# Latent attention's heads, norms, rotation and transposes moved between the columns of the input projection

## The chip, the cores and the metric

One core of one Trainium2 chip runs the whole program. The time is device microseconds of one execution; a kernel's time is the median of its runs. Everything is float32.

## What is computed

Two layers of a hybrid block over 256 latent tokens and 256 context tokens (D = 1024). A layer has modulation by a condition vector, a norm, one input projection, four branches (mLSTM, latent attention, pooling, short convolution), a gated merge with an output projection, and a mixture of 64 experts (top 6) with a shared expert. The part that the change moves is the projection of latent attention:

```python
cq, ckv, kr = split(h @ w_in[mla columns], [256, 384])
kv = (rms_norm(ckv, g_ckv) @ w_ukv).reshape(.., 4 heads, 64 + 64)   # k_nope, v
k  = rms_norm(concat([k_nope, k_rope]), g_kn)      # rotated for the latent tokens
q  = rms_norm((rms_norm(cq, g_cq) @ w_uq).reshape(.., 4 heads, 96), g_qn)   # rotated too
y  = softmax(q k^T / sqrt(96)) v                   # per head, blocks of 128 queries
mod = silu(c) @ w_mod + b_mod                      # both conditions, 6 * 1024 columns a layer
```

Layer 0 has queries for all 512 tokens; layer 1 only for the 256 latent ones, so there the columns of the projection that no context token needs are 256 wide instead of 512.

## The kernel before

Every engine runs a program written out by hand; semaphores join them, and nothing is reordered. Per layer the stages are `norm`, `input_projection`, `mlstm`, `latent_attention`, `merge`, `output_projection`, a second norm, router, experts and `combine`.

**Weights.** They stream through `ring`, four slots of 24 KB per partition, issued in order by the SP queue. `unit_order` lists the units (modulation pieces of 768 columns, 4 pieces of `w_in`, 8 of the gates, 2 of `w_out`, the shared expert, 64 experts), and `ring_places` gives each the slot whose holder is given up first; `slot_free` waits for the last use of that holder. Slot 1 holds the third piece of `w_in` together with `w_uq`, `w_ukv` and the pool weights (`IN_AUX`) until latent attention has used them.

**Input projection** (L677). 19 chunks of 128 columns, each 8 steps over K, go to banks 0 to 3 in turn: a matmul in float32 is two instructions, so a chunk has 16. VectorE copies the even chunks out (L1204), ScalarE the odd ones (L1807), and chunk n waits for the copy of chunk n - 4. The 16 gate columns and the 32 rotary key columns (L683) follow chunk 0. Chunks 1, 2 and 0 are the latent columns (`C_CQ`, `C_CQ + 1`, `C_CKV`), so they are there early. VectorE also does the forget gates, the pooling (after chunk 8), the convolution (after chunk 12) and, from chunk 14 on, `gate_levels` and the running maxima of the mLSTM gates, whose rows TensorE spreads over the partitions between half chunks (L713).

**Latent attention** (PE L798 to L877, DVE L1425 to L1511, ACT L1868 to L1914). After the mLSTM: VectorE squares the latent columns and applies their gains; TensorE sums the squares by a product with ones (L807, L808); ScalarE takes roots. Then four tiles of 128 tokens one after the other: TensorE makes the heads (L817 queries, L818 keys and values), ScalarE evicts them with their scale (L1882 to L1886), VectorE squares, reduces, normalises, applies gains and, for the two latent tiles, rotates (L1447 to L1470), TensorE transposes (L829), and VectorE (L1473) and ScalarE (L1894) copy the transposes out. In layer 0 the modulation of the pieces still missing (`later_modulation`, L607; 24 products, 48 instructions) fills TensorE's waits: eight pieces in the mLSTM, five here. Then 16 pairs (layer 1: 8) of a query tile and a head run in a pipeline of one: scores (L847), maximum (L1505), exponential (L1904), transposes (L857), copy (L1488), weighted values (L864).

```python
def later_modulation(i, k0, k1):
    ...
    last = modulation_unit(bank[7][:, 0:256], n, k0, k1)
```

Of the kernel before, what the change touches and what calls it, by code (L numbers as in the profile page):

```python
# [26 lines left out]
P = 128  # L27
# [16 lines left out]
NT = 4  # L44
# [13 lines left out]
WSLOTS = 4  # L58
WLEN = 6144
# [40 lines left out]
EARLY_MOD = 3  # L100
LATER_MOD = tuple((0, u) for u in range(EARLY_MOD, 8)) + tuple((1, u) for u in range(8))
# [12 lines left out]
def ring_places():  # L114
# [3 lines left out]
    for layer in range(DEPTH):  # L118
        given[layer * UNITS + U_IN + IN_AUX] = given[layer * UNITS + U_GATE] - 0.5
# [68 lines left out]
def build(nc, x, c, ctx_in, c_ctx, w_mod, b_mod, g_mix, g_ffn, w_in, ml_gate_bias, ml_head_gain, mla_g_cq,  # L188
# [3 lines left out]
    with ExitStack() as stack:  # L192
# [77 lines left out]
        qT_a = B[:, 0:2048].rearrange("p (h t) -> p h t", h=4)  # L270
        kT_a = B[:, 2048:4096].rearrange("p (h t) -> p h t", h=4)
        v_a = B[:, 4096:5120].rearrange("p (t h e) -> p t h e", t=4, h=4)
        pa = B[:, 5120:6144].rearrange("p (n k) -> p n k", n=2)
        paT = B[:, 6144:7168].rearrange("p (n k) -> p n k", n=2)
        qk_t = A[:, 0:768].rearrange("p (n h e) -> p n h e", n=2, h=4)
        qk_s = A[:, 1024:1792].rearrange("p (n h e) -> p n h e", n=2, h=4)
        qk_r = A[:, 1792:2304].rearrange("p (n h e) -> p n h e", n=2, h=4)[:, :, :, 0:ROPE]
        y_a = A[:, 2560:2816]
        sq_c = Y[:, 2:4, :]
        sq_kv = B[:, 0:512]  # L280
# [174 lines left out]

        def mod_rows(i):

            return Y[0:66, 2 if i < 8 else 3, 0:256]
# [18 lines left out]
        def _(sp):  # L477
            def unit_used(layer, u):
# [3 lines left out]
                if u < U_GATE:  # L482
                    return (win_p.at(layer, 5), win_p.at(layer, 11), qk_p.at(layer, 4), win_p.at(layer, 19))[u - U_IN]
# [8 lines left out]
            def slot_free(n):  # L492
                m = PRIOR[n]
                if m is not None:
# [95 lines left out]
        def _(pe):  # L590
# [33 lines left out]
            def later_modulation(i, k0, k1):  # L624
# [7 lines left out]
                last = modulation_unit(bank[7][:, 0:256], n, k0, k1)  # L632
# [3 lines left out]
            def later_turn(i):  # L636

                pe.wait_ge(fillr_ok, i + 1)
                for q in range(2):
                    last = nc.tensor.transpose(bank[7][:, q * P:q * P + 66], mod_rows(i)[:, q * P:(q + 1) * P],  # L640
# [21 lines left out]
            def input_projection(layer):  # L662
                base = layer * UNITS
                unit = -1
                for n, (_, u, col, ctx_too) in enumerate(IN_CHUNKS):
# [26 lines left out]
                    if n == 10:  # L692
                        gate_sums(layer)
                    if n == 12:
# [20 lines left out]
            def pool_branch(layer):  # L715
                size = TOUT[layer] * P
                w = w_slot(layer * UNITS + U_IN + IN_AUX)[:, 3328:3456].rearrange("p (g n) -> p g n", g=2)
                pe.wait_ge(*pool_in.at(layer, 1))
                for c in range(2):
                    for a in range(2):  # L720
                        q = slice(a * 64, a * 64 + 64)
                        last = mm(bank[6 + c][q, 0:size], w[q, c, :], pT[q, C_POOL + c, 0:size], start=True, stop=True)
# [75 lines left out]
            def latent_attention(layer):  # L798
# [1366 lines left out]
```

## Time and profile before

| | us |
|---|---|
| median of 3 runs (2685.13 to 2687.38) | 2685.84 |
| the profiled execution | 2687.72 |
| its span, first to last instruction | 2685.9 |
| TensorE busy | 2184.9 (81%) |
| VectorE / ScalarE / GpSimd busy | 655.9 / 362.2 / 384.5 |
| mean granted TensorE clock | 0.878 |
| HBM over the span | 232 GB/s |

Busy shares are means over stages with different limits, so what the change is worth is read from its own stages: which wait ends last there. The clock is given as a share of 2.4 GHz; 0.50 is 1.2 GHz.

### The profile page before, as it was taken

The numbers are of one execution on the slowest core, as the hardware profiler recorded it, in microseconds if no ns is written. First come the engines' busy times: TensorE is split into PE (matmuls) and PEld (weight loads), VectorE is DVE, ScalarE is ACT, GpSimd is POOL, SyncE is SP. The second block draws the span as 40 slices with busy tenths as digits, with TensorE's granted clock in tenths as the row PEclk, the third lists the DMA queues.
The fourth block names the chain that finished last, engine by engine and source line by source line (L and its number), as shares of the span: only waits on it lengthen the run. The fifth ranks groups of instructions, "written<-read, shape, count | busy, mean of one in ns | idle before, by whom it ended". The sixth has DMA issues, their size and how long they took to land.

```text
span 2685.9 us, 27601 instructions
## 1 busy us (share of the span) xinstructions
PE 2184.9 (81%) x10759; PEld 1248.9 (46%) x10759; DVE 655.9 (24%) x1512; ACT 362.2 (13%) x877; POOL 384.5 (14%) x319
## 2 busy tenths in 40 slices
PE   4997677999997798888888939748998788887874
PEld 1444434444335344444444516426875444544542
DVE  2045442111115211111111132542223211111111
ACT  1001221000001011111111111121110111111110
POOL 0000000000001322222222210000000332332331
PEclk8999786999986899989989969756998898899997
DMA  9116660221212189999999852110443599999995
GB/s 350 47 47 227 220 226 0 78 78 67 94 47 111 67 313 383 354 360 358 358 356 361 330 204 79 40 39 1 157 161 127 211 396 384 377 393 385 376 384 181
DMA packets 198061, 585.91 MB, mean 218 GB/s; under 512 B 29018, under 2 KB 36008, under 8 KB 197548
## 3 DMA queue, kind: packets, MB, share of 16 engines
q1 hardware_dynamic: 162720, 531.92, 51.7%
q0 software_dynamic: 32480, 41.99, 6.4%
q10 hardware_dynamic: 2732, 10.23, 1.0%
q8 instruction: 88, 1.44, 0.2%
q14 instruction: 41, 0.34, 0.0%
HBM read 577.39 MB, written 46.04 MB: 232 GB/s over the span
## 4 chain that ended last, share of the span: by engine, by line
PE 57%; DMA 28%; DVE 9%; issue 2%; SPq 2%; ACT 1%; POOL 0%; POOLq 0%; DVEq 0%; ACTq 0%
DMA ring<-in_moe_w 23%; PE bank L896 12%; PE bank L677 8%; PE bank L1012 7%; PE bank L1007 4%; PE bank L926 3%; PE bank L900 3%; PE bank L1035 3%; DMA f_rows<-A 2%; PE bank L607 2%; PE bank L1030 2%; PE bank L999 1%; DMA ring<-in_w_mod 1%; PE bank L864 1%; SPq L499 1%
## 5 line engine op out<-in xcount | busy, mean ns | idle before, releaser
L1012 PE MATMUL bank<-ring,B 128*64 128x256 f32 x3488 | 468.2, 429 | 150.8 <-DMA ring<-in_moe_w 150.0
L1012 PEld LDWEIGHTS bank<-ring,B 128*64 128x64 f32 x3488 | 272.4, 155 | 322.4 <-DMA ring<-in_moe_w 169.2
L896 PE MATMUL bank<-hT,ring 128*128 128x512 f32 (+1 forms) x1024 | 345.7, 491 | 9.2 <-DVE A L1513 9.2
L2057 POOL DMA_INDIRECT f_rows<-A x128 | 203.2, 1587 | 815.1 <-DMA f_rows<-A 506.9
L896 PEld LDWEIGHTS bank<-hT,ring 128*128 128x128 f32 x1024 | 197.1, 193 | 147.3 <-issue 133.3
L1657 DVE TENSOR_TENSOR B<-bank,B 128x128 f32<-128x128 f32 (+1 forms) x128 | 39.8, 311 | 792.7 <-ACT B L1957 792.7
L677 PE MATMUL bank<-hT,ring 128*128 128x512 f32 (+1 forms) x608 | 218.3, 515 | 2.3 <-DVE hT L1190 2.3
L1035 PE MATMUL bank<-ring,B 128*64 128x256 f32 x1744 | 212.2, 385 | 1.0 <-ACT B L1965 1.0
L2087 POOL DMA_DIRECT2D h_rows<-B x6 | 3.2, 541 | 1330.5 <-ACT B L1949 1330.5
L1007 PE MATMUL bank<-ring,B 128*128 128x512 f32 x304 | 146.2, 637 | 23.6 <-DMA ring<-in_moe_w 22.5
L677 PEld LDWEIGHTS bank<-hT,ring 128*128 128x128 f32 x608 | 114.7, 190 | 101.6 <-issue 93.3
L1035 PEld LDWEIGHTS bank<-ring,B 128*64 128x64 f32 x1744 | 115.7, 136 | 61.6 <-ACT B L1965 1.3
L2051 POOL DMA_INDIRECT B<-h_rows,A x128 | 133.4, 1042 | 75.1 <-issue 37.6
L1957 ACT ACTIVATE B<-bank 128x128 f32<-128x128 f32 (+1 forms) x128 | 37.6, 294 | 730.0 <-PE bank L1012 569.9
L999 PE MATMUL bank<-cst,B 128*128 128x128 f32 x588 | 103.8, 305 | 25.2 <-DMA B<-h_rows,A 25.2
L1519 DVE TENSOR_TENSOR A<-bank,A 128x512 f32<-128x512 f32 (+1 forms) x64 | 35.7, 558 | 347.8 <-PE bank L900 347.8
L999 PEld LDWEIGHTS bank<-cst,B 128*128 128x128 f32 x588 | 82.8, 209 | 77.0 <-issue 77.0
L1667 DVE TENSOR_SCALAR A<-bank,A 128x256 f32<-128x256 f32 (+1 forms) x128 | 67.0, 523 | 185.7 <-PE bank L1035 128.6
L1007 PEld LDWEIGHTS bank<-ring,B 128*128 128x128 f32 x304 | 60.5, 204 | 97.1 <-issue 72.5
L1969 ACT ACTIVATE A<-bank,A 128x256 f32<-128x256 f32 (+1 forms) x128 | 64.8, 506 | 219.3 <-PE bank L1035 150.4
L900 PE MATMUL bank<-Y,ring 128*128 128x512 f32 (+1 forms) x256 | 93.0, 486 | 0.0
L607 PE MATMUL bank<-ring,silu_c 128*2 128x256 f32 x768 | 72.5, 439 | 23.6 <-DVE mod L1149 9.5
(291 smaller groups left out, 1879.3 us busy)
## 6 DMA issues: line engine op xcount, KB each, us to landing
ring<-in_moe_w SPq DMA_DIRECT2D x384, 1024.0 KB
ring<-in_w_mod SPq DMA_DIRECT2D x16, 3072.0 KB
ring<-in_w_gate SPq DMA_DIRECT2D x16, 2048.0 KB
ring<-in_w_in SPq DMA_DIRECT2D x4, 3072.0 KB
ring<-in_w_branch SPq DMA_DIRECT2D x16, 512.0 KB
ring<-in_w_out SPq DMA_DIRECT2D x4, 2048.0 KB
ring<-in_moe_ws SPq DMA_DIRECT2D x6, 1024.0 KB
ring<-in_w_in SPq DMA_DIRECT2D x2, 2752.0 KB
```

Source lines behind the costliest of these rows:

```text
L607: last = mm(out[32 * g:32 * g + 2, :], silu_c[:, :, k], w[:, k, g * 256:(g + 1) * 256], start=(k == 0), stop=(k == KD - 1))
L677: last = mm(bank[n % 4][:, 0:size], w[:, k, col:col + P], hT[:, k, 0:size], start=(k == 0), stop=(k == KD - 1))
L896: last = mm(bank[c % 2][:, 0:size], wg[:, k, c * P:(c + 1) * P], hT[:, k, 0:size], start=(k == 0), stop=(k == KD - 1))
L900: last = mm(bank[2 + c % 2][:, 0:size], wb[:, k, c * P:(c + 1) * P], Y[:, j // 2 * 2 + k, 0:size], start=(k == 0), stop=(k == 1))
L926: last = mm(bank[e % 2][:, :], accT[:, k, t * P:(t + 1) * P], w[:, k, :], start=(k == 0), stop=(k == KD - 1))
L999: last = nc.tensor.transpose(to, rows, ident)
L1007: last = mm(bank[2][:, :].rearrange("p (i f) -> p i f", i=2), xT[:, k * P:(k + 1) * P], w13[:, :, k, :], start=(k == 0), stop=(k == KD - 1))
L1012: last = mm(bank[2][64 * j:64 * j + 64, 0:256].rearrange("p (i f) -> p i f", i=2), xT[:, at:at + 64], w13[:, :, k, j * P:(j + 1) * P], sta ...
L1035: last = mm(bank[4 + half][64 * g:64 * g + 64, 0:256], act_j, w2[:, j, at:at + 256], start=(j == 0), stop=(j == 1))
L1667: return v.tensor_scalar(ysb[:, slot, 0:n], bank[4][:, 0:n], by, None, ALU.mult)
L2051: pool.indirect_dma_start(out=xg[:, slot, 0:8 * CAPS[form]], out_offset=None, in_=rows_of(h2_rows, layer, form), in_offset=bass.IndirectOf ...
L2057: pool.indirect_dma_start(out=rows_of(f_rows[acc], layer, form), out_offset=bass.IndirectOffsetOnAxis(ap=rows, axis=0), in_=ysb[:, slot, 0 ...
```

## The change

1. `latent_sums`, `latent_qk` and `latent_turn` on TensorE, `latent_squares`, `latent_scales`, `latent_heads` and `latent_keys` on VectorE and `latent_sums`, `latent_heads` and `latent_queries` on ScalarE are called inside `input_projection`: the sums after chunk 4, tile t's heads after chunk 6 + 2t, its transposes two chunks later. `gate_levels` moves from chunk 14 to chunk 6, `gate_sums` from 10 to 5, the pool products from chunk 12 to 13.
2. What the tiles leave (`qT_a`, `kT_a`, `v_a`, `qk_t`) now lies in ring slot 3, as B is used by the mLSTM in between. That slot takes no unit but experts; all others have three slots.
3. The five modulation pieces of layer 0 run in the attention's pairs, three steps of K (18 instructions), three and two (12) per pair, between the transposes of the probabilities and the wait for their copy, in bank 0.

```diff
+LATENT_AT = (6, 8, 10, 12, 14)
 ...
     for n in order:
-        slot = min(range(WSLOTS), key=lambda i: -1 if held[i] is None else given[held[i]])
+        expert = n % UNITS >= U_EXP
+        if n % UNITS == U_EXP:
+            held[LATENT] = ("latent", n // UNITS)
+            given[held[LATENT]] = given[n - U_EXP + U_GATE]
+        free = [i for i in range(WSLOTS) if expert or i != LATENT]
+        slot = min(free, key=lambda i: -1 if held[i] is None else given[held[i]])
 ...
@@ TensorE, input_projection
-                    if n == 10:
+                    if n == 4:
+                        latent_sums(layer)
+                    if n == 5:
                         gate_sums(layer)
-                    if n == 12:
+                    if n in LATENT_AT[1:]:
+                        latent_turn(layer, LATENT_AT.index(n) - 1)
+                    if n in LATENT_AT[:4]:
+                        latent_qk(layer, LATENT_AT.index(n))
+                    if n == 13:
                         pool_branch(layer)
@@ gate_spread
-                    pe.wait_ge(*pool_y.at(layer, 2))
+                    pe.wait_ge(*kT_ok.at(layer, NT))
+                    pe.wait_ge(*qT_ok.at(layer, TOUT[layer]))
@@ attention, weighted_values
+                    if layer == 0 and n >= 3 and n % 3 == 0:
+                        later_turn(7 + n // 3)
                     pe.wait_ge(*ae_ok.at(layer, n + 1))
 ...
                     last.then_inc(at_p.sem, 1)
+                    if layer == 0 and n < 15:
+                        later_modulation(8 + n // 3, n % 3 * 3, min(n % 3 * 3 + 3, KD))
                     pe.wait_ge(*at_ok.at(layer, n + 1))
@@ VectorE, input_projection
                     if n == 2:
+                        dve.wait_ge(*win_v.at(layer, 2))
+                        dve.wait_ge(*win_a_ok.at(layer, 1))
+                        latent_squares(layer)
                         gate_values(layer)
                     elif n == 4:
                         forget_values(layer)
+                        latent_scales(layer)
+                    elif n == 6:
+                        gate_levels(layer)
+                        latent_heads(layer, 0)
                     elif n == 8:
+                        latent_keys(layer, 0)
+                        latent_heads(layer, 1)
 ...
                         pool_branch(layer)
+                    elif n == 10:
+                        latent_keys(layer, 1)
+                        latent_heads(layer, 2)
                     elif n == 12:
+                        latent_keys(layer, 2)
+                        latent_heads(layer, 3)
 ...
                         conv_branch(layer)
                     elif n == 14:
-                        gate_levels(layer)
+                        latent_keys(layer, 3)
+                        dve.wait_ge(*pool_p.at(layer, 2))
+                        spread_row(layer, 0)
                         spread_maxima(layer, 0, 3)
@@ ScalarE, input_projection
                 for n in range(1, len(IN_CHUNKS), 2):
+                    if n == 5:
+                        latent_sums(layer)
+                    elif n - 1 in LATENT_AT:
+                        t = LATENT_AT.index(n - 1)
+                        if t >= 1:
+                            latent_queries(layer, t - 1)
+                        if t < NT:
+                            latent_heads(layer, t)
```

How the instructions stand, on TensorE first, in layer 0 around chunks 5 to 9 of the projection. Before, each chunk is 8 products, and after chunk 10 the gate sums (L702, L703) are all that stands between them:

```order
L677 MATMUL bank<-hT,ring 128x512 x64
L702 MATMUL bank<-sm,cst 128x4x4 x2
L703 MATMUL bank<-sm,cst 128x32
L677 MATMUL bank<-hT,ring 128x512 x16
L722 MATMUL bank<-A,ring 64x512 x4
```

Now (L689 is the chunk, L842 and L843 the heads of a tile, L855 its transposes):

```order
L689 MATMUL bank<-hT,ring 128x512 x8
L842 MATMUL bank<-ring,A 128x384 x2
L843 MATMUL bank<-ring,A 128x512
L689 MATMUL bank<-hT,ring 128x512 x16
L855 MATMUL bank<-cst,ring 96x128 x8
L842 MATMUL bank<-ring,A 128x384 x2
L843 MATMUL bank<-ring,A 128x512
L689 MATMUL bank<-hT,ring 128x512 x16
```

The heads of a tile and its transposes stand two chunks apart. On VectorE at the same place, from chunk 8's copy (L1229) on, what now stands ahead of the pooling (L1313) and so ahead of chunk 10's copy:

```order
L1229 COPY B<-bank 128x512
L1522 COPY ring<-bank 96x4x128
L1493 COPY ring<-sm 128x4x32
L1494 TENSOR_TENSOR B<-ring 128x768
L1495 TENSOR_REDUCE sm<-B 128x8
L1497 RECIPROCAL sm<-sm 128x8
L1498 TENSOR_TENSOR ring<-ring,sm 128x768
L1500 TENSOR_TENSOR ring<-ring,row 128x384 x2
L1509 TENSOR_TENSOR B<-ring,cst 128x8x32
L1514 TENSOR_TENSOR B<-ring,cst 128x8x8 x4
L1516 TENSOR_TENSOR ring<-B 128x8x32
L1313 MEMSET B 128x544
```

Before, the copy was followed by the pooling at once. On TensorE in layer 0's attention, one pair (L868 scores, L880 transposes, L889 values), now with its part of a modulation piece (L619):

```order
L868 MATMUL bank<-ring 128x512
L880 MATMUL bank<-cst,B 128x128 x4
L619 MATMUL bank<-ring,silu_c 2x256 x9
L889 MATMUL bank<-ring,B 128x64 x4
```

Before, the transposes were followed by the wait for their copy.

## Rows read from the trace of the kernel before

**Rows 1.** Windows: stretch, length, busy PE, PEld, DVE, ACT, POOL; clock, DMA share, GB/s
```profile
313.00:380.00 67.00, 47.87 (x330) 26.57 (x330) 27.18 (x59) 10.92 (x28) 0.00 (x0) 0.75 0.49 173
380.00:447.00 67.00, 50.22 (x186) 34.62 (x185) 22.02 (x58) 13.21 (x37) 0.00 (x0) 0.63 0.22 79
910.00:1500.00 590.00, 507.39 (x2758) 278.21 (x2760) 97.01 (x234) 87.54 (x234) 153.91 (x119) 0.92 0.94 345
```

**Rows 2.** Timeline, layer 0 from the mLSTM's last output to the merge: start, duration
```profile
311.81 1.12 DVE L1420 SCALAR_TENSOR_TENSOR Y<-bank,par,A 128x128 f32<-128x128 f32 x4 [0.27 <-PE bank L794]
...
354.06 3.63 PE L607 MATMUL bank<-ring,silu_c 128*2 128x256 f32 x48
...
374.11 5.21 PE L607 MATMUL bank<-ring,silu_c 128*2 128x256 f32 x48 [0.96 <-DVE par L1149]
...
380.47 1.98 PE L847 MATMUL bank<-B 96*128 96x512 f32 x4 [0.33 <-DVE par L1149]
...
446.03 0.69 PE L872 MATMUL bank<-cst,A 128*128 128x128 f32 x2 [0.73 <-DVE A L1495]
```

**Rows 3.** Timeline, the same in layer 1, with a tile's wait and VectorE's start on tile 2
```profile
1760.10 1.12 DVE L1420 SCALAR_TENSOR_TENSOR Y<-bank,par,A 128x128 f32<-128x128 f32 x4 [1.01 <-ACT A L1866]
...
1778.96 1.94 PE L829 MATMUL bank<-cst,A 128*96 128x128 f32 x8 [8.05 <-DVE A L1470]
...
1796.95 0.23 DVE L1447 COPY A<-sm 128x128 f32<-128x128 f32 x1 [1.82 <-ACT B L1886]
...
1800.21 1.09 PE L829 MATMUL bank<-cst,A 128*96 128x128 f32 x4 [4.17 <-DVE A L1454]
...
1809.11 3.78 PE L847 MATMUL bank<-B 96*128 96x512 f32 x4 [0.85 <-DVE B L1473]
1812.97 1.12 PE L857 MATMUL bank<-cst,B 128*128 128x128 f32 x4
```

**Rows 4.** Timeline of TensorE in the input projection, layer 0 and (last row) layer 1
```profile
93.15 55.20 PE L677 MATMUL bank<-hT,ring 128*128 128x512 f32 x128
...
180.69 1.10 PE L713 MATMUL bank<-A,cst 128*128 128x512 f32 x2 [2.14 <-issue]
...
217.85 1.10 PE L733 MATMUL bank<-cst,A 128*128 128x128 f32 x8 [0.85 <-DVE A L1204]
...
1622.41 27.89 PE L677 MATMUL bank<-hT,ring 128*128 128x256 f32 x128
```

**Rows 5.** Timeline of VectorE, first and last instruction of layer 1's pooling (17 in all)
```profile
1643.92 0.51 DVE L1272 MEMSET B<- 128x544 f32 x1
...
1651.13 0.42 DVE L1286 TENSOR_TENSOR A<-B,A 64x256 f32<-64x256 f32 x1
```

**Rows 6.** Timeline of TensorE in attention: layer 0's pairs, then layer 1's
```profile
386.75 0.60 PE L857 MATMUL bank<-cst,B 128*128 128x128 f32 x4
388.48 1.10 PE L864 MATMUL bank<-B 128*128 128x64 f32 x8 [1.13 <-DVE B L1488]
...
390.34 0.60 PE L857 MATMUL bank<-cst,B 128*128 128x128 f32 x4
...
423.90 0.63 PE L857 MATMUL bank<-cst,B 128*128 128x128 f32 x2
425.16 1.11 PE L864 MATMUL bank<-B 128*128 128x64 f32 x4 [0.63 <-DVE B L1488]
...
427.03 0.63 PE L857 MATMUL bank<-cst,B 128*128 128x128 f32 x2
...
1818.44 1.06 PE L857 MATMUL bank<-cst,B 128*128 128x128 f32 x4
1820.29 1.97 PE L864 MATMUL bank<-B 128*128 128x64 f32 x8 [0.78 <-DVE B L1488]
...
1823.86 1.06 PE L857 MATMUL bank<-cst,B 128*128 128x128 f32 x4
```

**Rows 7.** Timeline of TensorE at the start, the second modulation piece
```profile
30.80 6.18 PE L607 MATMUL bank<-ring,silu_c 128*2 128x256 f32 x48 [6.16 <-DMA ring<-in_w_mod]
```

More of the change, by code:

```diff
@@ L718, in pool_branch @@
                 pe.wait_ge(*pool_in.at(layer, 1))
+                pe.wait_ge(*qk_ok.at(layer, NT))
                 for c in range(2):
@@ L833, in latent_attention, with latent_qk @@
-                if layer == 0:
-                    later_modulation(12, 0, KD)
-                    later_turn(12)
-                    pe.wait_ge(fillv_ok, 13)
+            def latent_qk(layer, t):
+                w = w_slot(layer * UNITS + U_IN + IN_AUX)
+                w_uq = w[:, 2048:2816].rearrange("p (c n) -> p c n", c=2)
+                w_ukv = w[:, 2816:3328]
+                tok = slice(t * P, (t + 1) * P)
+                if t == 0:
+                    w_need(layer * UNITS + U_IN + IN_AUX)
+                    pe.wait_ge(*rtc_ok.at(layer, 1))
+                else:
+                    pe.wait_ge(*qk_ok.at(layer, t))
+                if t < TOUT[layer]:
+                    for c in range(2):
+                        mm(bank[5][:, 0:384], pT[:, C_CQ + c, tok], w_uq[:, c, :], start=(c == 0), stop=(c == 1))
+                mm(bank[6][:, :], pT[:, C_CKV, tok], w_ukv, start=True, stop=True).then_inc(qk_p.sem, 1)
@@ new lines, in latent_turn @@
+            def latent_turn(layer, t):
+                pe.wait_ge(*qkn_ok.at(layer, t + 1))
+                if t >= 1:
+                    pe.wait_ge(*kT_ok.at(layer, t))
+                    pe.wait_ge(*qT_ok.at(layer, min(t, TOUT[layer])))
+                for n in range(2):
+                    if n == 0 and t >= TOUT[layer]:
+                        continue
+                    for h in range(HEADS):
+                        last = nc.tensor.transpose(bank[(4, 7)[n]][0:QK, h * P:(h + 1) * P], qk_t[:, n, h, :], ident)
+                last.then_inc(qkt_p.sem, 1)
@@ L1107, in _ @@
                 mlstm(layer)
-                latent_attention(layer)
+                attention(layer)
                 merge(layer)
@@ L1435, in latent_attention, with latent_scales @@
                      sqc_ok, layer, 1)
+            def latent_scales(layer):
+                tiles = TOUT[layer]
                 dve.wait_ge(*rtc_ok.at(layer, 1))
@@ L1480, in latent_attention, with latent_keys, attention @@
+            def latent_keys(layer, t):
+                dve.wait_ge(*qkt_p.at(layer, t + 1))
+                v.tensor_copy(kT_a[0:QK, :, t * P:(t + 1) * P], bank[7][0:QK, :].rearrange("p (h t) -> p h t", h=4)
+                              ).then_inc(kT_ok.sem, 1)
+            def attention(layer):
+                tiles = TOUT[layer]
                 pairs = [(t, h) for t in range(tiles) for h in range(HEADS)]
@@ L1507, in latent_attention @@
                     if n >= 1:
+                        if layer == 0 and n >= 4 and n % 3 == 1:
+                            later_modulation(7 + (n - 1) // 3)
                         turned(n - 1)
@@ L1746, in _ @@
                 mlstm(layer)
-                latent_attention(layer)
+                attention(layer)
                 merge(layer)
@@ L1898, in latent_attention, with latent_queries, attention @@
+            def latent_queries(layer, t):
+                if t < TOUT[layer]:
+                    act.wait_ge(*qkt_p.at(layer, t + 1))
+                    fn(qT_a[0:QK, :, t * P:(t + 1) * P], bank[4][0:QK, :].rearrange("p (h t) -> p h t", h=4), ACT.Copy
+                       ).then_inc(qT_ok.sem, 1)
+            def attention(layer):
+                tiles = TOUT[layer]
                 pairs = [(t, h) for t in range(tiles) for h in range(HEADS)]
@@ L2033, in _ @@
                 mlstm(layer)
-                latent_attention(layer)
+                attention(layer)
                 merge(layer)
```

195 lines of the change are left out of this document (80 added, 115 removed).

## The prediction

> **What bounds the kernel now.** I read the windows by stage first. The experts of layer 0 keep the DMA engines 0.94 busy at 345 GB/s [rows 1]: that stage is as long as its weights take, and it begins when the work before it is done, so time saved ahead of it moves it as a whole. Latent attention's preparation is another kind of stage: from 313 to 380 us no engine is full, PE 47.87 of 67 us, DVE 27.18, and the clock is 0.75 [rows 1]. The timeline shows why. It is a relay: TensorE makes a tile's heads, ScalarE evicts, VectorE normalises, and TensorE stands for 8.05 us before it can transpose a tile with queries and 4.17 us before one of keys alone [rows 3]. In layer 0 a modulation piece (3.63 us [rows 2]) fills part of each wait. The input projection is the opposite: TensorE runs 128 instructions in 55.20 us without a hole, 0.431 us each at full clock [rows 4], while VectorE has little to do. So the change takes a relay off the path and hides it behind a stage that TensorE fills.
>
> **What is removed.** The mLSTM's last output is written at 311.81 + 1.12 = 312.93 and the first scores start at 380.47 [rows 2]: 67.5 us in layer 0. In layer 1 from 1760.10 + 1.12 = 1761.22 to 1809.11 [rows 3]: 47.9 us. Both go, since attention now waits only for that output.
>
> **What the projection gains, layer 0.** TensorE's instructions are the same, at the warm price. Sums of squares: 24 instructions that each load 128 columns of weights, priced as a warm transpose, 1.10 / 8 = 0.1375 us [rows 4]: 3.3 us (bounds: a third of that, twice it). Heads: four of 384 columns at 0.75 x 0.431 and two of 512 at 0.431 make 2.15 us a tile, 8.6 in four. Transposes: 32 x 0.1375 = 4.4. Together 16.3 us. Waits: two chunks are 14 us, the relay 8.05, so a tile is ready when its transposes come. VectorE is in order, and its copy of chunk 10 stands behind tile 1 and a pooling (17 instructions, in layer 1 7.6 us [rows 5]; twice as wide here, under 12 us); counted from the end of chunk 8 that is about 3.3 + 8 + 12 = 23 us, while chunk 14 wants it at 46. The hole before the first spread of the gate rows, 2.14 us [rows 4], stays at about 1.7: `gate_levels` has gone, the copy of the last keys has come. Layer 0 pays 15.9 us.
>
> **Layer 1.** Sums 16 x 0.1375 = 2.2, heads 2 x 2.15 + 2 x 0.86 = 6.0, transposes 24 x 0.1375 = 3.3: 11.5 us. Here a chunk is half as wide, 27.89 / 128 x 16 = 3.49 us [rows 4], and two of them, 7.0 us, are less than the relay of 8.05. Tiles 0 and 1 each leave TensorE waiting 1.1 us. Tile 2 waits for VectorE: after tile 1 (8.05 us from its heads) come the pooling, 1643.92 to 1651.55 = 7.6 us [rows 5], two copies of 1.1, and tile 2's own 1800.21 - 1796.95 = 3.3 [rows 3], 20.0 us in all; TensorE fills 17.0 of them with chunks 9 to 12 (14.0), its wait for tile 1, tile 1's transposes and tile 2's heads, so about 3.0 are open. Tile 3 has two chunks of 7.0 us and waits for nothing. 11.5 + 5.2 - 0.4 for the smaller hole is 16.3 us. After a wait the clock can drop: a piece that began just after one took 5.21 us instead of 3.63 [rows 2], 1.6 us. I add 2 us for one or two such drops.
>
> **Layer 0's attention with modulation in it.** Before, it runs from 380.47 to 446.72 [rows 2], 66.2 us. A pair of 512 keys takes 390.34 - 386.75 = 3.59 us at full clock with TensorE idle for 1.13, and 5.42 us at half with 0.78 idle; one of 256 takes 427.03 - 423.90 = 3.13 us at half, 0.63 idle [rows 6]. An instruction of a modulation piece costs 3.63 / 48 = 0.076 us warm [rows 2] and 6.18 / 48 = 0.129 cold [rows 7]; a pair gets 18 or 12, so 1.36 or 0.91 us warm, 2.32 or 1.55 cold. The stage now starts cold, for there is no dense work ahead of it: first scores to first transposes 3.9 us (layer 1's [rows 3]). I take two cold pairs, 2 x (5.42 - 0.78 + 2.32) = 13.9 us, then full clock, since a dense piece raised it within 5.21 us before [rows 2] and this pipeline has no holes left: six pairs at 3.59 or 3.82, 22.5 us; seven of 256 keys at 2.7 (half of the 2.5 busy, plus the piece), 19 us; output turns, last pair and five short turns of modulation, 8 us. Sum 67.3: about 1 us more than before. The bounds: warm at once 61; cold throughout 99.
>
> **The ring.** Units other than experts have three slots instead of four. At the start `w_in`'s first piece now waits for the first modulation piece (done at 30.80 - 6.16 = 24.64), but the queue is still bringing the second at that time, which lands at 30.80 [rows 7]: nothing lost. Its last piece is issued after chunk 4 and needed eight chunks later, 28 us in layer 1, for 3.1 MB, 9.1 us at 345 GB/s [rows 1]. A gate piece is 80 instructions of 0.431, 34 us of TensorE (17 in layer 1), against 2.6 MB in 7.6 us: two others are still in hand. The shared expert's load is issued a piece later, with the experts' first ones behind it, tens of us ahead of their use. Table loads and POOL are as before. I take 0; if a cover fails, 7.6 to 9.1 us a load.
>
> **The sum.** 67.5 - 15.9 - 1 = 50.6 in layer 0, 47.9 - 16.3 - 2 = 29.6 in layer 1, 80 us. The profiled execution took 2687.7 us (2 above the median shown), so 2608 us. Its own range, 2598 to 2618, takes in the sums' bounds, the warm-up from 61 us to two more cold pairs, and a few us more or less of waiting in the projection.
>
> **Rivals.** (a) *Attention in layer 0 stays at 1.2 GHz.* For it: the clock was 0.63 from 380 to 447 although TensorE was busy 50.22 of 67 us [rows 1], and layer 1's pairs ran at 5.42 us from first to last. Against: modulation fills the idle part, and dense pieces did raise the clock. Then pairs cost 6.95 or 6.2 us and the narrow ones 4.8 or 4.05, the stage 99 us instead of 67: 2640 us. The Trainium skill has this as a rule against the change, in "TensorE: Matmul & The Clock Gate", "A second HAM failure mode: psum-queue depth-cycling": a matmul stream that cycles through PSUM banks idles briefly between groups, the clock swings, and each burst pays for it. By that rule the time would be (a)'s; the trace agrees for the pairs without modulation and doesn't show one with it. 12%.
> (b) *VectorE becomes the projection's bound.* If each of its tiles takes half as long again behind copies and pooling, layer 1's waits grow from 5 to about 15 us and layer 0 gets some 5 us: 2623. For it: layer 1 has no slack at three tiles. Against: a relay's pieces are the same instructions on the same sizes. 12%.
> (c) *Slower: the three slots starve the stream.* If a slot is refilled too late, the load of a gate piece lies open: 7.6 us, 16 times, 122 us, and 2608 + 122 = 2730. It decides once a load takes longer than the two other pieces' work, 34 us in layer 1; it takes 7.6. 2%.
> (d) *Layer 1's attention warms too*, as it comes nearer to dense work: eight pairs from 5.42 to 3.59 us, 14.6 us, 2593. Against: the cold mLSTM still lies between. 4%.
> (e) *The relay isn't hidden*, TensorE waits in the projection for what it waited for before: 2686. Against: two chunks lie between in the order of the instructions. 1%.
>
> **How the numbers follow.** The forecast, 2608, has 69%. The range 2594 to 2634 takes in its own range, (b), nearly (d) and the milder part of (a), half of the pairs cold; outside are the full (a), (c) and (e). A measurement here can tell 0.2%, 5.4 us, from no change; every case but (c) and (e) is faster by more than that: faster 0.97, same 0.01, slower 0.02.
>
> **What would show it.** Right: in both layers the first scores start within 0.3 us of the mLSTM's last output; the projection is 16 us longer in both layers; TensorE's waits for L855 are none in layer 0 and about 1, 1 and 3 us in layer 1; the clock in layer 0's attention is over 0.85 from its third pair on; the experts' stage is as long as before at 0.94 DMA. Wrong: waits for DMA in merge or projection, holes before chunks 12 to 14 that VectorE's copies end, pairs of over 4.5 us in layer 0.

## The result, and the profile after

| | before | after |
|---|---|---|
| median, four runs each | 2686.61 (2685.13 to 2688.78) | 2592.15 (2590.02 to 2599.09) |
| ratio, 95% interval | | 0.9645 (0.9628 to 0.9662) |
| the profiled execution, its span | 2687.72, 2685.9 | 2599.09, 2597.3 |
| mean granted TensorE clock | 0.878 | 0.899 |

94.5 us less by the medians, 88.6 by the two profiled spans: after's profiled execution is the longest of its four. The forecast was 2608 and the range 2594 to 2634, so the sign held and the median lies 2 us under the low end.

Windows of the changed kernel come first, as [rows 1] was read. The columns are those named there. The stretches are: the wait ahead of attention and then attention in layer 0, the experts of layer 0, and the first chunks of the projection, the mLSTM and the attention of layer 1.

```profile
313.00:332.00 19.00, 9.57 (x73) 4.79 (x70) 10.45 (x28) 6.19 (x7) 0.00 (x0) 0.72 0.81 308
332.00:398.00 66.00, 54.86 (x435) 31.33 (x436) 25.90 (x68) 14.44 (x42) 0.00 (x0) 0.91 0.59 215
...
856.00:1446.00 590.00, 505.10 (x2773) 277.48 (x2773) 97.92 (x236) 88.27 (x236) 155.08 (x119) 0.94 0.94 346
...
1543.00:1574.00 31.00, 30.62 (x121) 18.39 (x121) 4.60 (x18) 5.28 (x10) 0.00 (x0) 0.94 0.00 1
...
1635.00:1721.00 86.00, 58.69 (x236) 40.14 (x236) 45.20 (x128) 15.85 (x34) 0.00 (x0) 0.70 0.09 31
1721.00:1773.00 52.00, 39.14 (x117) 25.73 (x118) 17.14 (x31) 7.88 (x20) 0.00 (x0) 0.50 0.00 0
```

The experts still run at 0.94 DMA and 346 GB/s: that stage moved as a whole. Layer 0's attention went from a clock of 0.63 to 0.91, layer 1's is at 0.50. The timeline of TensorE in layer 0 shows the projection's inserts, the end of the mLSTM and the start and end of attention (L855 a tile's transposes, L842 and L843 its heads, L814 the mLSTM's output, L868, L880 and L889 a pair, L619 a modulation piece):

```profile
65.20 8.80 PE L689 MATMUL bank<-hT,ring 128*128 128x512 f32 x16 [1.16 <-DVE hT L1215]
...
142.04 1.04 PE L855 MATMUL bank<-cst,ring 128*96 128x128 f32 x8
142.92 1.46 PE L842 MATMUL bank<-ring,A 128*128 128x384 f32 x4
...
328.71 1.12 PE L814 MATMUL bank<-cst,A 128*128 128x128 f32 x4 [7.32 <-DVE A L1452]
330.21 1.20 PE L814 MATMUL bank<-cst,A 128*128 128x128 f32 x4 [0.38 <-DVE Y L1459]
332.11 3.78 PE L868 MATMUL bank<-ring 96*128 96x512 f32 x4 [0.70 <-DVE Y L1459]
336.05 1.12 PE L880 MATMUL bank<-cst,B 128*128 128x128 f32 x4
337.09 2.17 PE L619 MATMUL bank<-ring,silu_c 128*2 128x256 f32 x18
...
341.04 0.60 PE L880 MATMUL bank<-cst,B 128*128 128x128 f32 x4
341.57 1.47 PE L619 MATMUL bank<-ring,silu_c 128*2 128x256 f32 x18
...
344.83 0.60 PE L880 MATMUL bank<-cst,B 128*128 128x128 f32 x4
...
392.58 0.44 PE L897 MATMUL bank<-cst,A 128*128 128x128 f32 x2 [0.73 <-DVE A L1542]
```

No insert in the projection has a wait in front of it. The first scores start where the mLSTM's last output ends, as against 67.5 us later [rows 2]. In attention the transposes of one pair are 4.99 us ahead of the next once, then 3.79: one cold pair, the first. From the first scores to the last L897 it is 392.58 + 0.44 - 332.11 = 60.9 us, before 66.2 [rows 2].

The same view in layer 1: three tiles that wait, a fourth that does not, and the start of attention.

```profile
1593.28 1.08 PE L855 MATMUL bank<-cst,ring 128*96 128x128 f32 x8 [1.08 <-DVE ring L1516]
...
1604.42 1.08 PE L855 MATMUL bank<-cst,ring 128*96 128x128 f32 x8 [1.00 <-DVE ring L1516]
...
1616.51 0.64 PE L855 MATMUL bank<-cst,ring 128*96 128x128 f32 x4 [3.25 <-DVE ring L1500]
...
1632.79 0.60 PE L855 MATMUL bank<-cst,ring 128*96 128x128 f32 x4
...
1721.38 3.78 PE L868 MATMUL bank<-ring 96*128 96x512 f32 x4 [1.02 <-DVE Y L1459]
```

The waits are 1.08, 1.00, 3.25 and none; the forecast had 1.1, 1.1, 3.0 and none.

From the timelines of the kernels below, named by their numbers, comes a table of stages, one profiled execution each (the changed kernel again, numbers 3 and 4 are told in the text). The boundaries are the projection's first chunk, the first spread gate row, the mLSTM's last output, the first scores, the merge's first product, the experts' gate spread behind the output projection and the first chunk of layer 1.

| us | before | after | 1 | 2 | 6 | 5 | 7 | 8 | 9 | 10 |
|---|---|---|---|---|---|---|---|---|---|---|
| L0 projection | 115.9 | 131.6 | 115.9 | 129.9 | 129.9 | 129.9 | 131.6 | 129.9 | 129.9 | 129.9 |
| L0 mLSTM | 132.2 | 135.2 | 135.0 | 135.2 | 135.0 | 132.3 | 136.1 | 134.9 | 134.9 | 135.0 |
| L0 relay | 67.5 | 0.1 | 59.2 | 0.1 | 0.1 | 0.1 | 0.1 | 0.1 | 0.1 | 0.1 |
| L0 attention, to merge | 70.8 | 65.5 | 65.2 | 65.6 | 65.7 | 65.5 | 67.4 | 65.6 | 65.6 | 63.5 |
| L0 experts, to layer 1 | 869.7 | 865.7 | 863.5 | 865.3 | 867.1 | 865.5 | 866.3 | 863.9 | 866.9 | 865.2 |
| L1 projection | 74.1 | 91.7 | 74.1 | 75.2 | 86.5 | 94.4 | 92.8 | 92.7 | 86.5 | 88.2 |
| L1 mLSTM | 86.3 | 86.3 | 86.5 | 86.3 | 86.3 | 86.3 | 87.7 | 86.3 | 86.3 | 86.3 |
| L1 relay | 47.9 | 0.1 | 47.9 | 48.7 | 0.1 | 0.0 | 0.0 | 0.0 | 0.1 | 0.0 |
| L1 attention, to merge | 51.2 | 51.3 | 51.2 | 51.2 | 51.3 | 41.1 | 51.3 | 43.2 | 38.6 | 38.6 |

### The profile page after: what moved, and what is told of

Same layout as the page of the kernel before. It is cut to its first block, busy times and chain, and to the rows that moved or that the text cites. A ratio compares the mean times of both kernels' runs of the same rounds, so it can differ in the third digit from the quotient of the medians.

```text
span 2597.3 us, 27604 instructions
## 1 busy us (share of the span) xinstructions
PE 2145.9 (83%) x10759; PEld 1221.7 (47%) x10759; DVE 655.2 (25%) x1512; ACT 361.6 (14%) x877; POOL 383.9 (15%) x319
## 4 chain that ended last, share of the span: by engine, by line
PE 58%; DMA 29%; DVE 8%; issue 2%; SPq 2%; ACT 1%; POOL 0%; POOLq 0%; DVEq 0%; ACTq 0%
DMA ring<-in_moe_w 24%; PE bank L921 13%; PE bank L689 8%; PE bank L1037 7%; PE bank L1032 5%; PE bank L951 3%; PE bank L925 3%; PE bank L1060 3%; DMA f_rows<-A 2%; PE bank L619 2%; PE bank L1055 2%; PE bank L1024 2%; DMA ring<-in_w_mod 1%; PE bank L998 1%; SPq L511 1%
## 5 line engine op out<-in xcount | busy, mean ns | idle before, releaser
L689 PE MATMUL bank<-hT,ring 128*128 128x512 f32 (+1 forms) x608 | 223.5, 521 | 2.3 <-DVE hT L1215 2.3
L689 PEld LDWEIGHTS bank<-hT,ring 128*128 128x128 f32 x608 | 115.7, 192 | 104.5 <-issue 96.5
L619 PE MATMUL bank<-ring,silu_c 128*2 128x256 f32 x768 | 76.7, 451 | 25.3 <-DVE mod L1174 9.5
```

The lines of the kernel that those rows point to most:

```text
L619: last = mm(out[32 * g:32 * g + 2, :], silu_c[:, :, k], w[:, k, g * 256:(g + 1) * 256], start=(k == 0), stop=(k == KD - 1))
L689: last = mm(bank[n % 4][:, 0:size], w[:, k, col:col + P], hT[:, k, 0:size], start=(k == 0), stop=(k == KD - 1))
```

## The experiments

Each ran beside the kernel before on its chip, so its ratio is to that. A ratio's difference of 0.001 is 2.7 us.

**The changed kernel again**, with no edit, as the reference of the first group.

> The changed kernel once more, to place its median and to see where its runs differ. Theory 1 (layer 0's attention went warm after one pair, 60.9 us against 67 forecast, and the rest of the gain is the two relays): the same stage lengths again, median 2590 to 2595 us, attention in layer 0 59 to 63 us. Theory 2 (part of the gain was luck of the clock or of the expert stream in those four runs): median 2598 or more, attention in layer 0 over 64 us in this profile.

2595.67 us, ratio 0.9656 (0.964 to 0.9672): 93.8 us under the 2689.43 of before there. Its stages are those of after to within 2 us. One of them differs in a way that bears on a term of the forecast. Behind the third wait of layer 1's projection the granted clock is 0.59 here from 1613 to 1620 us, and 1.00 in after behind the same wait; the transposes, heads and chunk that follow took 2.8 us longer together (L843 1.91 us, in after 1.02):

```profile
1613.09 1.09 PE L855 MATMUL bank<-cst,ring 128*96 128x128 f32 x4 [3.25 <-DVE ring L1500]
1613.97 1.91 PE L843 MATMUL bank<-ring,A 128*128 128x512 f32 x2
```

**1. One part alone.** Only the five modulation pieces are moved, in the kernel before.

```diff
@@ latent_attention, before the pairs
-                    if layer == 0:
-                        later_modulation(8 + t, 0, KD)
@@ attention, weighted_values
+                    if layer == 0 and n < 15:
+                        later_modulation(8 + n // 3, n % 3 * 3, min(n % 3 * 3 + 3, KD))
```

> The kernel before with one part of the change: the modulation pieces 8 to 12 go from the relay into layer 0's attention; latent attention's preparation stays behind the mLSTM in both layers. Theory: a piece in the relay fills waits, so without the five of them layer 0's relay falls from 67.5 us to 53 to 59 (the waits they filled come back, layer 1's relay of the same kind takes 47.9), and the attention, before 66.2 us and mostly at 1.2 GHz, goes to 61 to 64 us with a granted clock over 0.85 from its second or third pair on. Together 9 to 19 us less than the kernel before: 2670 to 2680 us. Rival (a clock that rises only because the projection's dense work has moved next to it): pairs stay over 4.5 us, attention 90 to 99 us, the kernel 10 to 25 us slower than before.

2671.83 us, ratio 0.9946 (0.9931 to 0.9961), 16.2 us less. The relay fell to 59.2, and the attention from 70.8 to 65.2 with one cold pair (4.8 us from transposes to transposes, then 3.8):

```profile
379.15 1.12 PE L855 MATMUL bank<-cst,B 128*128 128x128 f32 x4
380.19 1.98 PE L611 MATMUL bank<-ring,silu_c 128*2 128x256 f32 x18
...
383.96 0.60 PE L855 MATMUL bank<-cst,B 128*128 128x128 f32 x4
...
387.75 0.60 PE L855 MATMUL bank<-cst,B 128*128 128x128 f32 x4
```

What lay ahead was the relay, not a dense stage (from 336 to 378 us TensorE was busy 19.22 of 42 us, at a clock of 0.70), so the warm attention is the pieces' own work. The rival is out.

**2. The other part, one layer.** Layer 1's latents go back behind the mLSTM.

```diff
+LATE = (False, True)
@@ TensorE, input_projection
-                    if n == 4:
+                    if n == 4 and not LATE[layer]:
                         latent_sums(layer)
```

> The change in layer 0 alone: in layer 1 latent attention's preparation is put back behind the mLSTM as it was before the change. Theory: layer 1's relay is 47.9 us again and its projection 17 us shorter (74 us), so 30 us more than the changed kernel: 2621 to 2629 us; layer 0 is as in the changed kernel to within 2 us, and layer 1's attention 51 us, cold. Rival (part of layer 0's gain was a later state of clock or queue that layer 1 pays or gets back): over 2634 or under 2616 us.

2627.42 us, ratio 0.9775 (0.976 to 0.9789). Relay 48.7, projection 75.2, all of layer 0 as in after but for the first chunk (7.11 us, in after 8.80). The parts of the gain follow by subtraction, in this order: pieces 16.2, latents of layer 0 2671.8 - 2627.4 = 44.4, latents of layer 1 32 to 35 (2627.4 less 2595.7 or 2592.2). In another order they would be split otherwise: 8.3 of the pieces' 16.2 are relay (67.5 to 59.2), which the latents' move takes away as well.

**3. Thin pieces.** In layer 0's attention pieces 8 to 12 keep only their last step of K (six instructions each; the other 210 are left out of the computation).

```diff
-                last = modulation_unit(bank[mod_bank(i)][:, 0:256], n, k0, k1)
+                if i < 8:
+                    last = modulation_unit(bank[mod_bank(i)][:, 0:256], n, k0, k1)
+                elif k1 == KD:
+                    w = w_slot(n).rearrange("p (k c) -> p k c", k=KD)
+                    for g in range(3):
+                        last = mm(bank[0][32 * g:32 * g + 2, 0:256], silu_c[:, :, 7],
+                                  w[:, 7, g * 256:(g + 1) * 256], start=True, stop=True)
```

> The changed kernel, but of the five modulation pieces in layer 0's attention only the last of 8 steps of K is computed (6 instructions a piece instead of 48), so 210 instructions are left out and layer 1 gets wrong modulation values. Theory 1 (the pieces carry the clock): layer 0's attention stays at 1.2 GHz, 16 pairs at 5.42 and 3.13 us, 78 to 83 us instead of 60.9, total 2608 to 2614 us although there is less work. Rival (attention warms by itself after the mLSTM, the pieces only fill): pairs at 3.6 us and narrower ones at 2 us, stage 50 to 55 us, 2583 us.

2599.02 us, ratio 0.9675 (0.9656 to 0.9694); the stage 72.3 us instead of 65.5, 6.8 longer with less work in it. The windows of it, then those of after over the same stretches (its first scores start at 329.66 us, those of after at 332.11):

```profile
340.00:364.00 24.00, 18.25 (x99) 12.08 (x99) 9.09 (x24) 5.70 (x15) 0.00 (x0) 0.86 0.56 196
364.00:392.00 28.00, 23.14 (x88) 15.76 (x89) 8.95 (x32) 5.54 (x19) 0.00 (x0) 0.50 0.66 246
```

```profile
340.00:364.00 24.00, 21.62 (x178) 12.47 (x180) 9.60 (x24) 5.58 (x15) 0.00 (x0) 1.00 0.50 177
364.00:392.00 28.00, 24.69 (x226) 14.90 (x220) 9.89 (x36) 6.42 (x21) 0.00 (x0) 1.00 0.75 271
```

It warmed later, and fell back for all of the narrow pairs; after stayed at full clock. From the first scores to the last turn of the outputs, as the expectations count it, the stage is 67.7 us, between the two of them: neither "always cold" nor "always warm" holds for a pipeline with gaps.

**4. A filler in layer 1's attention.** Nine products without use in each pair, where the changed kernel is cold throughout.

```diff
+    for i in range(9):
+        mm(bank[0][0:2, 0:256], silu_c[:, :, 0], hT[:, i % KD, 0:256], start=True, stop=True)
```

> The changed kernel with 9 products (18 instructions) in each of layer 1's 8 attention pairs, where layer 0 has its modulation pieces; they write a part of bank 0 that nobody reads, so work is added and the result stays. Theory 1 (what keeps attention's clock up is work in its holes): layer 1's pairs go from 5.42 us to about 3.85 after one or two pairs, clock 1.00 from the second pair on, stage 6 to 9 us shorter, 2585 us. Rival (the clock does not follow, the fill is only more work): pairs of 6.95 us, stage 12 us longer, 2604 us.

2606.7 us, ratio 0.9692 (0.967 to 0.9714), 10 us worse in that stage (61.3). The clock did as forecast, the price did not: 18 instructions took 4.05 us at full clock, 0.225 each, against 0.08 for a piece's. From its timeline:

```profile
1738.83 0.60 PE L886 MATMUL bank<-cst,B 128*128 128x128 f32 x4
1739.36 4.05 PE L652 MATMUL bank<-hT,silu_c 128*2 128x256 f32 x18
```

**5. The same filler as a piece has it**, in three column groups:

```diff
+    for k in range(n):
+        for g in range(3):
+            mm(out[32 * g:32 * g + 2, 0:256], silu_c[:, :, k % KD], hT[:, k % KD, 0:256],
+               start=(k == 0), stop=(k == n - 1))
```

> The changed kernel, with nine products without use (2 x 256 each, in three column groups as a modulation piece has them) in every pair of layer 1's attention, where a pair of 512 keys takes 5.42 us at a granted clock of 0.50. Theory 1 (the pieces, not what lies ahead of layer 0's attention, raise its clock; and the 0.225 us an instruction of the earlier filler came from its one column group): the nine take 1.4 to 1.6 us warm, 0.08 us an instruction, two or three pairs stay cold (7.0 us), the others take 3.6 to 3.9 us: stage 51.3 -> 41 to 46 us, the time 5 to 10 us under the changed kernel's. Rival A (an instruction costs 0.225 us for what it reads, hT, and not for its group): 18 take 4 us, stage 61 us again, 10 us longer. Rival B (such a thin fill does not raise the clock): pairs of 7 us, stage 64 us.

2587.03 us, ratio 0.9634 (0.962 to 0.9647); the stage 41.1 us. Adding work shortened it by 10.2. The whole kernel shows less of it: the ratio is 0.001 to 0.002 under those of the changed kernel's two measurements, 3 to 6 us, and the intervals overlap.

```profile
1721.35 1.11 PE L887 MATMUL bank<-cst,B 128*128 128x128 f32 x4 [0.15 <-ACT B L1973]
1722.39 2.54 PE L652 MATMUL bank<-hT,silu_c 128*2 128x256 f32 x18
...
1726.72 0.60 PE L887 MATMUL bank<-cst,B 128*128 128x128 f32 x4
1727.25 1.47 PE L652 MATMUL bank<-hT,silu_c 128*2 128x256 f32 x18
```

1.47 us for 18 instructions of the same shapes on the same `hT`, so it was not the reading of `hT` that made number 4 dear. The edit changes two more things beside the column groups: it accumulates, and takes another column of `silu_c` each time. But an instruction of layer 1's projection, also 256 moving columns and accumulating, at one place, takes 27.89 / 128 = 0.218 us [rows 4]. So 0.225 is the ordinary price at one place, and the groups are what divides it by three. One pair is cold here too (5.37 us). The Trainium skill, "TensorEngine Tiling (Array Packing)", "Key Properties", says that different tiles of the array load and multiply in parallel; the trace agrees, with 0.08 against 0.225 us.

**6. VectorE's order.** The pooling goes behind chunk 10 on VectorE, the wait of tile 2 being put down to it.

```diff
                         latent_heads(layer, 1)
-                        pool_branch(layer)
                     elif n == 10:
                         latent_keys(layer, 1)
                         latent_heads(layer, 2)
+                        pool_branch(layer)
```

> The changed kernel with VectorE's pooling moved from chunk 8 to chunk 10, behind the third tile of heads. Theory 1 (layer 1's third tile waits for the pooling ahead of it): TensorE's wait of 3.25 us before that tile's transposes goes to about 0, no new one over 1 us, layer 0 unchanged, 3 us less: 2589 us. Rival (the wait moves on to the pool products or to chunk 14's copy, as VectorE has the same work): the projection of layer 1 keeps its length within 1 us, 2592 us.

2592.93 us, ratio 0.9642 (0.9623 to 0.9661); by the times it can't be told from the changed kernel. The stage shows it: layer 1's projection 86.5 for 91.7, with no wait before tile 2's transposes.

```profile
1602.68 1.08 PE L855 MATMUL bank<-cst,ring 128*96 128x128 f32 x8 [1.01 <-DVE ring L1516]
...
1611.37 0.60 PE L855 MATMUL bank<-cst,ring 128*96 128x128 f32 x4
```

3.25 of the 5.2 us are the wait. Of the other 2, 1.7 are the first chunk, which took 7.11 us here and 8.80 in after (its window from 1543 us has a clock of 0.94), the same code in both. Without this edit the stage is 90.0 us in numbers 3 and 4 and up to 94.4 in number 5, so 3.5 us is what the edit takes off where the clock is the same.

**7. A filler in layer 1's mLSTM**, twelve products at each of the two places where layer 0 has half a piece.

```diff
                         if layer == 0:
                             later_modulation(e - 1, 0, 4)
+                        else:
+                            fill(bank[7], 4)
```

> The changed kernel, with twelve products without use (three column groups) at each of the two places of each output of layer 1's mLSTM where layer 0 runs a modulation piece's halves: 8 x 24 instructions, 1.9 us each group warm, 3.1 cold. The stage takes 86.3 us at a mean granted clock of 0.70, TensorE busy 58 of them. Theory: the clock rises over 0.8 there and stays up into the first pairs of the attention, the stage is 82 to 87 us, and the attention behind it starts warm, its first two pairs at 3.6 us, and falls back to 5.42: 46 to 50 us instead of 51.3; in all 2 to 8 us less. Rival (the stage is a chain through VectorE, and the filler only adds to it): stage 92 to 100 us, attention 51.3, the time 6 to 14 us more.

2599.57 us, ratio 0.9666 (0.9652 to 0.9679). Neither case. The clock rose as hoped, but nothing came of it:

```profile
1637.00:1718.00 81.00, 64.05 (x424) 37.60 (x424) 40.52 (x115) 12.76 (x30) 0.00 (x0) 0.89 0.09 33
1718.00:1725.00 7.00, 1.11 (x4) 0.71 (x4) 5.25 (x15) 3.39 (x4) 0.00 (x0) 0.70 0.00 0
1725.00:1776.00 51.00, 38.78 (x116) 25.36 (x116) 16.71 (x30) 7.10 (x19) 0.00 (x0) 0.50 0.00 0
```

The mLSTM took 87.7 us instead of 86.3: the higher clock did not shorten it (VectorE was busy 40.52 of the 81 us; what bounds it was not tested). In the 7 us between it and the scores TensorE did 1.11 us of work. That is where the clock fell: smaller windows of the same trace give 1.00 from 1700 to 1720 us, 0.68 from 1720 to 1722 and 0.50 from then on. Attention began cold.

**8. A filler in that hole**, in both layers, and nowhere else.

```diff
                     later_turn(7)
+                fill(bank[0], (12, 8)[layer])
                 pe.wait_ge(*hn_ok.at(layer, 1))
```

> The changed kernel, with products without use only in the hole that lies in both layers ahead of the attention, between the mLSTM's last products and the transposes of its output (TensorE stands for 7.32 us in layer 0, 5.52 in layer 1): 72 instructions in layer 0 (5.7 us warm), 48 in layer 1 (3.8 warm, 6.2 cold). Theory (this hole lowers the clock, and makes the one cold pair of layer 0's attention): layer 0's first pair runs at 1.2 GHz no more, its attention is 1 to 3 us shorter (first scores to merge 65.5 -> 62.5 to 64.5 us); in layer 1 the first one or two pairs are warm and the rest fall back to 5.42 us, stage 51.3 -> 47 to 50. The time 2 to 6 us under the changed kernel's. Rival (the first scores' clock is set by something else, and the filler delays the transposes): stages as before or 1 us longer, the time the same or up to 2 us more.

2587.32 us, ratio 0.9628 (0.9615 to 0.9641). Layer 1 gained more than forecast, 51.3 to 43.2: its first four pairs are warm without any filler of their own, the last four cold. Layer 0 gained nothing, against the forecast of 1 to 3 us. Layer 1 from its timeline:

```profile
1716.73 1.98 PE L876 MATMUL bank<-ring 96*128 96x512 f32 x4 [1.21 <-DVE Y L1467]
1719.71 0.66 PE L888 MATMUL bank<-cst,B 128*128 128x128 f32 x4 [1.00 <-ACT B L1972]
...
1734.06 1.79 PE L876 MATMUL bank<-ring 96*128 96x512 f32 x2
```

**9. Three edits together**: 5, 6 and 8.

> Three edits on the changed kernel together: VectorE's pooling behind chunk 10 in place of chunk 8, the filler of nine products in each pair of layer 1's attention, and the filler in the hole ahead of both layers' attention. If they add up: 5 (pooling: layer 1's projection 91.7 -> 86.5 us) + 10 (layer 1's attention 51.3 -> 41) + 1 to 5 (the holes) = 16 to 20 us under the changed kernel's, 2573 to 2580 us. Rival (what one gives another takes, as the clock of a later stage pays): 8 to 12 us under, 2581 to 2588 us.

2576.93 us, ratio 0.9596 (0.958 to 0.9612), 109.8 under the 2686.72 of before there. Its interval lies clear under those of the changed kernel; by the ratios it is 13 to 16 us faster than that, where 16 to 20 were expected if the three add up, and 8 to 12 if not. Layer 1's projection is 86.5 us and its attention 38.6. In layer 0 the transposes ahead of the scores are warm and the scores cold; what stands idle ahead of each is 2.03, 0.81 and 0.70 us, and the clock is 1.00 up to 326.5 us, 0.91 in the last 0.7 us before the scores and 0.50 in them:

```profile
316.70 5.36 PE L652 MATMUL bank<-hT,silu_c 128*2 128x256 f32 x72
324.09 0.66 PE L822 MATMUL bank<-cst,A 128*128 128x128 f32 x4 [2.03 <-DVE A L1462]
325.55 0.95 PE L822 MATMUL bank<-cst,A 128*128 128x128 f32 x4 [0.81 <-DVE Y L1469]
327.21 3.78 PE L876 MATMUL bank<-ring 96*128 96x512 f32 x4 [0.70 <-DVE Y L1469]
```

**10. The idle time closed too**: layer 0's filler is 96 instructions, and six more stand between the last transposes and the scores.

```diff
-                fill(bank[0], (12, 8)[layer])
+                fill(bank[0], (16, 8)[layer])
...
+                fill(bank[3], 1)
                 pe.wait_ge(*yml_ok.at(layer, TOUT[layer]))
```

> As the kernel with the three edits, with layer 0's filler in the hole longer (96 instructions in place of 72, 7.2 us, so that the 2.02 us of idle before the transposes close) and one product in three groups more between the last transposes and the first scores of both layers. In the kernel with three edits layer 0's transposes ran warm (0.66 us) and its first scores cold all the same (3.78 us). Theory (the idle that is left, 2.02 + 0.81 + 0.70 us, lowers the clock just before the scores): first scores 1.9 to 2.1 us, first pair warm, stage 65.5 -> 61.5 to 63.5 us, the time 1 to 4 us under the 2576.9 of the three edits. Rival (the clock falls there whatever TensorE does in the hole): first scores at 3.78 us again, stage 65.5 us, the time within 2 us of 2576.9.

2576.36 us, ratio 0.957 (0.955 to 0.9589), 113.7 under the 2690.03 of before there. The stage is 63.5 instead of 65.6 us; the times alone don't tell it from number 9, as the intervals overlap.

```profile
325.47 0.66 PE L822 MATMUL bank<-cst,A 128*128 128x128 f32 x4 [0.31 <-DVE A L1463]
326.94 0.95 PE L822 MATMUL bank<-cst,A 128*128 128x128 f32 x4 [0.81 <-DVE Y L1470]
327.82 0.61 PE L652 MATMUL bank<-hT,silu_c 128*2 128x256 f32 x6
328.59 1.98 PE L877 MATMUL bank<-ring 96*128 96x512 f32 x4 [0.17 <-DVE Y L1470]
```

The first scores take 1.98 us, not 3.78. So the one cold pair of layer 0 goes once the idle time just ahead of it is filled; which of the two gaps that were closed matters more, no run tells.

## What the prediction had right, and the term that it had wrong

**What was removed**, 67.5 and 47.9 us: measured, 67.5 and 47.8 are gone, and numbers 1 and 2 give them back part by part. Rival (e) is out.

**The projection of layer 0**, forecast +15.9: +15.7 by the profile, but 1.7 of that is the very first chunk, 8.80 us at the lower clock where before had 7.11 for the same code. In six of the other kernels the stage is 129.9, +14.0: the sums cost 2.6 us (24 instructions) and not 3.3, a tile's transposes 0.88 (142.92 - 142.04) and not 1.1. The changed kernel's second profile has the slow first chunk too. In three more (numbers 3, 4 and 7) it is 131.6 with a first chunk of 7.11, and there the chunk behind the sums is the slow one, as number 7's timeline has it (L836 and L837 are the sums, first and last, L696 the chunk):

```profile
105.66 0.50 PE L836 MATMUL bank<-cst,Y 128*128 128x1 f32 x4
...
108.03 0.36 PE L837 MATMUL bank<-cst,Y 128*128 128x1 f32 x2
108.26 8.81 PE L696 MATMUL bank<-hT,ring 128*128 128x512 f32 x16
```

So in three of the eleven profiles with the sums at this place the chunk behind them lost 1.7 us to the clock, which no step had. No run takes the sums away and leaves the rest, so that they are the cause is not shown. The hiding itself held without a wait.

**The projection of layer 1**, forecast +16.3 and 2 for the clock: +17.6 by the profile, 1.7 of it the slow first chunk again. The inserts and waits by themselves come to +15.9 (90.0 us in numbers 3 and 4), with the three waits nearly as worked out (the 20.0 us for tile 2 count its two copies at 1.1 us together). The 2 us for a clock drop behind a wait did not occur in after, but the term was right to be there: in four of the seven profiles with this code (the changed kernel again, 5, 7 and 8) the third wait was followed by a drop of 2.8 us. Number 6 shows that the third is VectorE's pooling, as the step said. Rival (b) did not come: VectorE's tiles took no longer behind copies.

**Layer 0's attention is the step that failed**: "I take two cold pairs, 13.9 us, then full clock". Two pairs took 4.99 + 3.79 = 8.8 us, 5.1 less. One was cold, and it cost 4.99 and not 6.95, because the clock rose within it: its transposes took 1.12 us as at 1.2 GHz, its piece 2.17, between the 2.54 of a cold one (number 5) and the 1.47 of a warm one, and its values 1.11 as at 2.4 GHz; from 337 to 340 us the clock is 0.50, 0.73 and 1.00, microsecond by microsecond. The remainder came to 48.2 instead of 49.5. The term was +1 and measured -5.3, 6.3 us off, and 61, which it came to, stood there only as its bound. Numbers 1 and 5 show the same one cold pair in other places, and number 10 removes it by closing gaps ahead of it. In numbers 4 and 7, with the same code in layer 0, the first pair took 5.29 us and one later piece 2.73 instead of 1.47, and the stage is 67.4: one cold pair is what most profiles show, not a fixed price.

Rival (a) would have made the stage 99 us: from 340 to 392 us the clock is 1.00 instead. The rule named for it, from the Trainium skill, "TensorE: Matmul & The Clock Gate", "A second HAM failure mode: psum-queue depth-cycling", told there of a bf16 kernel, has the clock swing between its levels when TensorE idles briefly between groups. Number 3, up and back down again, agrees with it; layer 1's pairs, 0.50 from first to last, agree as to the short idle times (0.78 us) but do not swing.

**Layer 1's attention** stayed cold at 51.3 us, so rival (d) did not happen. The reason given, the cold mLSTM ahead, is not what decides it: in number 7 the mLSTM had a clock of 0.89 and attention began cold all the same, behind 7 us with 1.11 us of work in which the clock fell. What it was priced at, 14.6 us for all pairs warm, number 9 comes near to, with filler: 51.3 to 38.6, 12.7 us.

**The ring**, forecast 0: no product of merge or projection waits for a DMA, the experts stage keeps its 0.94. Rival (c) is out.

**What no step had**: stages that the change doesn't touch. From the gates behind layer 0's output projection to layer 1's first chunk it was 869.7 us before and 863.5 to 867.1 in the others, number 1 among them, whose program there is that of before. Layer 0's mLSTM took 132.2 us before, 132.3 in number 5 and 134.9 to 136.2 in the others. These differences come and go with the granted clock under the same instructions. Between the two profiled spans they made -4.0 and +3.0, with merge, output projection, start and end another -0.2. The 88.6 us of the spans against the forecast 80 are then: attention 6.3 more than forecast, the two projections 0.9 more, untouched stages 1.2, 0.2 of rounding. The 5.9 us between 88.6 and the medians' 94.5 are that after's profiled execution ran 6.9 us over its median and before's 1.1 over its own. Its slow first chunks (1.7 in each layer) and its mLSTM (3) would make up for that if the other executions had them fast; no profile shows those, so it stays open.

**The range.** Its low end, 2594, came from rival (d), a case of 4%. The terms' own bounds, all on their good side together (attention 6.3, the sums at a third of their price 3.7, the 2 us for clock drops), reach 2596. Of the 15.9 us between 2608 and the median, 8.6 are the stages above, 5.9 the difference between the profiled executions and the medians, 1.1 that the forecast started from before's profiled execution, and the rest rounding. With the attention term alone put right the forecast is 2602, inside the range; what carried the median out of it was the sum with these others, and the 5.9, which is the part left open.

## What to carry to other kernels

A relay between engines of 50 to 70 us is worth moving into a stage that TensorE fills, at the price of its TensorE instructions alone, if two chunks of the full stage are longer than one turn of the relay: in layer 0 (14 us against 8) no wait was left, in layer 1 (7 against 8) one of 1 us for each of the first two tiles, and one of 3.25 behind the other work in VectorE's queue, which in some executions cost the clock as well. Work that must be done anyway belongs into the gaps of a latency-bound pipeline: a warm pair went from 3.59 to 3.79 us with 18 instructions in it, and they raised the clock of what they sat between. If there is none, a cheap filler can pay for itself (-10 us in its stage here). Where it stands matters: in the pairs themselves or in the gap just ahead of them it helped layer 1, in the stage before that gap it did not. Its form matters too, and its own price has to be measured.

## What the runs showed of the hardware

- 18 instructions of the same shapes (2 columns of weights, 256 moving) took 4.05 us at one place of the array and 1.47 us in three column groups (numbers 4 and 5).
- A burst of 48 such instructions ahead of layer 1's attention kept four pairs warm that have about 1.1 us of idle each, and the clock was at 0.50 from the fifth on (number 8). In layer 0 it fell between transposes and scores, with three gaps of 2.03, 0.81 and 0.70 us ahead (number 9), and did not once the first and the last were closed (number 10).
- Doing less made a stage longer (number 3: 72.3 us for 65.5) and doing more made one shorter (number 5: 41.1 for 51.3).
- The same instructions of a first chunk took 7.11 or 8.80 us, those of layer 0's mLSTM 132 or 135 us, by the clock alone: some 5 us of a profile's difference can come from there.
- The same wait of 3.25 us in a dense stream was followed by a clock drop that cost 2.8 us in four of seven profiles, and by none in the other three.
- 12 products by a column of ones (24 instructions), 2.6 us of thin work in a dense stream, were followed by a chunk at 8.81 us in three of eleven profiles and at 7.11 in the others.
